# Up products always first with reloads in that order, and the residual stream kept in memory until the end

## What was changed

H is stored to memory (hidden) block by block as the projection produces it. The third unit's down weights go into H's room (`third_w2`) ahead of the stores of the token rows, as soon as H has landed in memory, and no longer behind them; H is read back after the last weight reload, followed by the final norm's weights (gfr), which were loaded ahead of the units before. TensorE does the up product of the next unit ahead of the down product of this one in every unit, and VectorE and GpSimd follow that order. The reloads are issued in the order wa, wb of a unit, then w of the unit before it; the first w reload, which followed wb of its own slot, now follows wa and wb of the next slot.

```diff
@@ -424,6 +424,7 @@
     sqs = at("sqs", 98304, [P, 4, S])
     hA = at("hA", 160960, [P, KD, S])
     h2t = at("h2t", 114688, [P, NCH, D])
+    third_w2 = at("third_w2", 177344, [P, UNIT])
     m0 = SLOTS * 3 * UNIT * 4
     dg = [at("dg0", gf_at[0], [P, S]), at("dg1", gf_at[1], [P, S])]
     Xr = at("Xr", 177344, [P, KD, NCH, P])
@@ -659,9 +660,14 @@
 
         weights = (wa, wb, w2)
 
-        def early(u, k):
-
-            sp.dma_start(weights_at(u, k), weights[k][E0 + u]).then_inc(w_in[u][k], 16)
+        def early(u, k, there=None):
+
+            sp.dma_start(weights_at(u, k) if there is None else there, weights[k][E0 + u]).then_inc(w_in[u][k], 16)
+
+        def h_store(d):
+
+            job_read(sp, ("wo", d))
+            sp.dma_start(hd[:, d, :], H[:, d, :]).then_inc(h_home, 16)
 
         def chosen(j, k, e):
 
@@ -673,41 +679,64 @@
         early(1, 1)
         early(1, 2)
         early(2, 1)
+        for d in range(KD - 2):
+            h_store(d)
         job_full(sp, ("wo", KD - 2))
         early(0, 0)
+        h_store(KD - 2)
         job_full(sp, ("wo", KD - 1))
         early(0, 1)
+        h_store(KD - 1)
         early(1, 0)
         job_full(sp, ("ssq2",))
         early(2, 0)
+        sp.wait_ge(ha_ready, KD)
+        sp.wait_ge(sq7_ready, 1)
+        sp.wait_ge(h_home, 16 * KD)
+        early(2, 2, third_w2[:, :])
         for c in range(NCH):
             job_read(sp, ("h2tr", c))
             sp.dma_start(h2d[c * P:(c + 1) * P, :], h2t[:, c, :]).then_inc(h2_out, 16)
         job_full(sp, ("g2",))
-        for q in range(2):
-            sp.dma_start(gfr[q][:, :], gfin[:, q * S:q * S + S]).then_inc(const_in, 16)
-        sp.wait_ge(h2_out, 16 * NCH)
-        job_full(sp, ("pick", 1))
-        early(2, 2)
         sp.wait_ge(route_done, 3)
         n = sp.value_load(nbk[0:1, 1:2], min_val=1, max_val=MAXU)
-        with sp.Fori(0, ROUNDS) as i:
+        def down_of_previous(i, j, u):
+
+            with sp.If(u <= n):
+                e = sp.value_load(brow[0:1, bass.ds(u - 1, 1)], min_val=0, max_val=NE - 1)
+                sp.wait_ge(y_full[0], i * SLOTS + j)
+                chosen((j - 1) % SLOTS, 2, e)
+
+        with sp.If(SLOTS < n):
+            e = sp.value_load(brow[0:1, SLOTS:SLOTS + 1], min_val=0, max_val=NE - 1)
+            for k in range(2):
+                sp.wait_ge((wa_free, h_full[0])[k], 1)
+                chosen(0, k, e)
+        for j in range(1, SLOTS):
+            with sp.If(SLOTS + j < n):
+                e = sp.value_load(brow[0:1, SLOTS + j:SLOTS + j + 1], min_val=0, max_val=NE - 1)
+                for k in range(2):
+                    sp.wait_ge(w13_free if j == SLOTS - 1 else (wa_free, h_full[0])[k], j + 1)
+                    chosen(j, k, e)
+            down_of_previous(0, j, SLOTS + j)
+        with sp.Fori(1, ROUNDS) as i:
             for j in range(SLOTS):
                 u = i * SLOTS + j + SLOTS
                 with sp.If(u < n):
                     e = sp.value_load(brow[0:1, bass.ds(u, 1)], min_val=0, max_val=NE - 1)
-                    for k in range(3):
-
-                        if k < 2:
-                            sp.wait_ge(w13_free if j == SLOTS - 1 else (wa_free, h_full[0])[k], i * SLOTS + j + 1)
-                        else:
-                            sp.wait_ge(y_full[0], i * SLOTS + j + 1)
+                    for k in range(2):
+                        sp.wait_ge(w13_free if j == SLOTS - 1 else (wa_free, h_full[0])[k], i * SLOTS + j + 1)
                         chosen(j, k, e)
-
+                down_of_previous(i, j, u)
+
+        sp.wait_ge(y_full[0], SLOTS)
+        sp.dma_start(H[:, :, :], hd).then_inc(h_home, 16)
+        for q in range(2):
+            sp.dma_start(gfr[q][:, :], gfin[:, q * S:q * S + S]).then_inc(const_in, 16)
         nh = sp.value_load(nbk[0:1, 0:1], min_val=0, max_val=MAXU)
         for h, last in enumerate((n, nh)):
             sp.wait_ge(y_out[h], last * 16 + 16)
-            sp.sem_inc(rows_home, 1)
+            sp.sem_inc(idx_used, 1)
         for c in range(NCH):
             sp.dma_start(gat[:, :, c, :], ybuf.rearrange("(k c p) n -> p k c n", k=2, p=P)[:, :, c, :]
                          ).then_inc(gat_in[c], 16)
@@ -765,7 +794,7 @@
                 ins = nc.tensor.transpose(AT[h][:, q * P:q * P + P], sg[h][:, q * P:q * P + P], ID)
             ins.then_inc(at_full[h], 1)
 
-        def down(h, j, count, arrived_at):
+        def down(h, j, count, arrived_at, third=False):
 
             pe.wait_ge(at_ready[h], count)
             pe.wait_ge(y_read[h], count)
@@ -774,8 +803,8 @@
                 o = f % 2 * P + f // 2 * HALF
                 for c in range(2):
                     w = f * D + c * S
-                    ins = mm(YB[h][c * HALF:c * HALF + HALF, :], at_[h][:, o:o + HALF], weights_at(j, 2)[:, w:w + S],
-                             f == 0, f == 3)
+                    w2_ = third_w2[:, w:w + S] if third else weights_at(j, 2)[:, w:w + S]
+                    ins = mm(YB[h][c * HALF:c * HALF + HALF, :], at_[h][:, o:o + HALF], w2_, f == 0, f == 3)
             ins.then_inc(y_full[h], 1)
 
         def keep_warm(count):
@@ -1211,7 +1240,7 @@
         tokens_in(0, 1)
         tokens_in(1, 1)
         pe.wait_ge(slot_ready, 1)
-        def unit(i, q, ahead=False):
+        def unit(i, q, ahead=False, third=False):
 
             u, j = i * TRIO + q + 1, (q + 1) % SLOTS
             here, then = i * 48 + 16 * ((q + 1) // SLOTS + 1), i * 48 + 16 * ((q + 2) // SLOTS + 1)
@@ -1224,10 +1253,7 @@
                         up_and_gate(1, j, k + 1, here)
                         tokens_in(1, k + 2)
                 if ahead:
-                    down(0, j, u + 1, here)
-                else:
-                    with pe.If(nh <= k):
-                        down(0, j, u + 1, here)
+                    down(0, j, u + 1, here, third)
                 with pe.If(n > u + 1):
 
                     up_and_gate(0, (j + 1) % SLOTS, u + 2, then, True)
@@ -1238,17 +1264,17 @@
                         act_turn(1, k + 1)
                     with pe.If(n > u + 1):
                         tokens_in(0, u + 1)
+                if heavy:
+                    with pe.If(nh > k):
+                        down(1, j, k + 1, here)
                 if not ahead:
-                    with pe.If(nh > k):
-                        if heavy:
-                            down(1, j, k + 1, here)
-                        down(0, j, u + 1, here)
+                    down(0, j, u + 1, here, third)
 
         def rounds(i):
 
             with pe.If(n > i * TRIO + 1):
                 for q in range(SLOTS):
-                    unit(i, q, i + q == 0)
+                    unit(i, q, i + q == 0, i == 0 and q == 1)
                 with pe.If(n > i * TRIO + SLOTS + 1):
                     for q in range(SLOTS, 2 * SLOTS):
                         unit(i, q)
@@ -1266,6 +1292,7 @@
                                                 unit(late, q)
 
         rounds(0)
+        pe.wait_ge(h_home, 16 * KD + 16)
 
         for c in range(NCH):
             b = 4 + c % 2
@@ -2183,15 +2210,13 @@
                                     silu_times(1, k + 1)
                                     token_columns(1, k + 2)
                             with v.If(u < n):
-                                with v.If(k >= nh):
-                                    rows_out(0, u + 1, u + 1)
                                 with v.If(u + 1 < n):
                                     silu_times(0, u + 2)
                                     token_columns(0, u + 1)
-                                with v.If(k < nh):
-                                    if heavy:
+                                if heavy:
+                                    with v.If(k < nh):
                                         rows_out(1, k + 1, k + 1)
-                                    rows_out(0, u + 1, u + 1)
+                                rows_out(0, u + 1, u + 1)
 
         nine(0)
         with v.Fori(1, MAXU // TRIO) as later:
@@ -2351,15 +2376,13 @@
                                     with g_.If(k < nh):
                                         g_.wait_ge(xt_full[1], k + 2)
                                         gather(1, bass.ds(u * 2 + 4 * SLOTS + 1, 1), k + 3)
-                                with g_.If(k >= nh):
-                                    rows_home_at(0, bass.ds(u * 2, 1), u + 2)
                                 with g_.If(u + 1 < n):
                                     g_.wait_ge(xt_full[0], u + 1)
                                     gather(0, bass.ds(u * 2 + 6, 1), u + 2)
-                                with g_.If(k < nh):
-                                    if heavy:
+                                if heavy:
+                                    with g_.If(k < nh):
                                         rows_home_at(1, bass.ds(u * 2 + 1, 1), k + 2)
-                                    rows_home_at(0, bass.ds(u * 2, 1), u + 2)
```

(6 more changed lines are left out.)

## The computation

```python
def _moe(t, w_router, router_bias, w1, w3, w2):
    idx, wts = _route(t, w_router, router_bias)
    return _expert_ffn(t, idx, wts, w1, w3, w2)
...
    def expert_block(args):
        xb, e = args
        return (jax.nn.silu(xb @ w1[e]) * (xb @ w3[e])) @ w2[e]
```

## Where the time went without the edit

| what | value |
| --- | --- |
| median of 3 runs | 1127.25 us (1124.95 to 1127.71) |
| the profiled execution's own time | 1125.56 us |
| its span in the trace | 1123.7 us |
| TensorE (PE) busy | 1070.4 us, 95% of the span |
| SyncE's hardware queue | 264.68 MB, 58.9% of 16 engines' span |
| chain of waits that ended last | PE 81%, DMA 9%, DVE 5% |
| ering reloads | 28 each of wa, wb and w (3 of each early), 2048 KB a transfer |
| scatter of a unit's rows (expert_rows<-ysb) | x33, 8.1 us to landing (median) |

### Its profile

One profiled execution on the slowest core, in us unless ns is written; L12 is line 12 of the kernel. 1 busy time (PEld: TensorE's weight loads), 2 busy tenths in 40 slices (PEclk: granted clock), 3 DMA queues, 4 the chain that ended last, 5 costly groups with the idle time before them and its releaser, 6 DMA issues.

```text
span 1123.7 us, 16208 instructions
## 1 busy us (share of the span) xinstructions
PE 1070.4 (95%) x5795; PEld 686.0 (61%) x5795; DVE 563.6 (50%) x1007; ACT 321.3 (29%) x563; POOL 175.6 (16%) x255
## 2 busy tenths in 40 slices
PE   6999999999999999999999998999999999998776
PEld 4788888888777778777888875333333333332223
DVE  4778777667776778776644547121121112111114
ACT  4543222226544554432533342000000000000004
POOL 0000020001110324553000100212122222212110
PEclk9999999999999999999999999999999999999999
DMA  9522756640111222332322888999999999999976
GB/s 375 218 94 80 279 181 235 213 170 20 57 57 57 77 75 95 113 113 79 110 94 76 322 342 350 416 421 423 421 426 422 427 423 424 424 425 425 426 333 232
DMA packets 42000, 279.57 MB, mean 249 GB/s; under 512 B 7802, under 2 KB 8186, under 8 KB 30144
## 3 DMA queue, kind: packets, MB, share of 16 engines
q1 hardware_dynamic: 34496, 264.68, 58.9%
q0 software_dynamic: 7424, 13.80, 3.5%
HBM read 273.84 MB, written 13.40 MB: 256 GB/s over the span
## 4 chain that ended last, share of the span: by engine, by line
PE 81%; DMA 9%; DVE 5%; ACT 2%; issue 2%; DVEq 0%; POOL 0%; SPq 0%; ACTq 0%; POOLq 0%
PE psum L725 77%; DMA ering<-in_wb 7%; PE psum L1075 2%; PE psum L741 1%; DMA xr<-token_rows,tabt 1%; PE psum L765 1%; DMA Hx<-in_xT 1%; DVE ring_lo L1612 0%; DVE amx L1899 0%; DVE orow L2218 0%; DVE sc L1888 0%; ACT hcx L1293 0%; ACT ring_hi L1293 0%; ACT E L1293 0%; DVE hclo L1612 0%
## 5 line engine op out<-in xcount | busy, mean ns | idle before, releaser
L725 PE MATMUL psum<-ering,xs 128*64 128x512 f32 x1056 | 234.7, 595 | 11.5 <-DMA ering<-in_wb 6.9
L725 PE MATMUL psum<-Hhi,ring_hi 128*128 128x512 f32 x472 | 188.2, 399 | 0.2
L725 PE MATMUL psum<-Hlo,ring_hi 128*128 128x512 f32 x472 | 185.4, 393 | 0.2 <-DVE Hlo L1612 0.2
L725 PE MATMUL psum<-Hhi,ring_lo 128*128 128x512 f32 x472 | 183.4, 391 | 0.0
L725 PEld LDWEIGHTS psum<-ering,xs 128*64 128x64 f32 x1056 | 74.4, 137 | 154.4 <-issue 140.7
L1612 DVE TENSOR_TENSOR ring_lo<-ring,ring_hi 128x1024 fp32r<-128x1024 f32 x87 | 107.0, 1230 | 100.4 <-ACT ring_hi L1293 99.0
L1612 DVE TENSOR_TENSOR sg<-sg,psum 128x256 f32<-128x256 f32 x66 | 27.8, 421 | 225.7 <-ACT sg L1293 224.6
L725 PE MATMUL psum<-ering,at 128*64 128x512 f32 x528 | 119.5, 598 | 5.5 <-ACT at L1293 5.4
L1293 ACT ACTIVATE ring_hi<-ring 128x1024 fp32r<-128x1024 f32 x87 | 92.2, 1060 | 68.0 <-DMA ring<-in_stream 46.5
L725 PEld LDWEIGHTS psum<-Hhi,ring_hi 128*128 128x128 f32 x472 | 88.9, 188 | 20.2 <-issue 1.0
L725 PEld LDWEIGHTS psum<-Hhi,ring_lo 128*128 128x128 f32 x472 | 88.5, 188 | 19.7
(11 more groups left out here) (358 smaller groups left out, 1420.3 us busy)
## 6 DMA issues: line engine op xcount, KB each, us to landing
ering<-in_w SPq DMA_DIRECT2D x28, 2048.0 KB, 18.0
ering<-in_wb SPq DMA_DIRECT2D x28, 2048.0 KB, 23.7
ering<-in_wa SPq DMA_DIRECT2D x28, 2048.0 KB, 18.5
ring<-in_stream SPq DMA_DIRECT2D x87, 512.0 KB, 4.2
ada_ring<-in_stream SPq DMA_DIRECT2D x32, 512.0 KB, 3.7
ada<-in_adaw SPq DMA_DIRECT2D x4, 2048.0 KB, 10.3
Am<-decay_rows POOLq DMA_DIRECT2D x8, 512.0 KB, 4.3
gat<-expert_rows SPq DMA_DIRECT2D x4, 1024.0 KB, 7.9
```

Of the source, the lines that this page charges most:

```text
L725: return nc.tensor.matmul(out, lhsT, rhs, start=start, stop=stop)
```

## On the chip

Slower: a run takes 0.55% more time than it did.

| kernel | median of its runs | ratio to the kernel before | 95% interval |
| --- | --- | --- | --- |
| before | 1127.24 us (6 runs) | 1 | |
| changed | 1132.6 us (6 runs) | 1.0055 | 1.0042 to 1.0069 |
| changed, once more on another chip | 1130.45 us (before there: 1125.06 us) | 1.0044 | 1.0030 to 1.0057 |

The ratio is the estimate that the interval belongs to; the quotient of the two medians is 1.0048 in both comparisons. The change made the kernel slower by about half a per cent, 5 us. The changed kernel's profiled execution took 1133.79 us, with a span of 1131.9 us against 1123.7 us. That is 1.2 us over its median, while the profiled execution of before was 1.7 us under its own, so this pair of traces shows some 3 us more than the medians do.

A forecast was written before the change was run, and what follows sets the result against it. The prediction took full DMA engines to bound the experts, the end being set by the landing of the last of 75 reloads. It summed its terms to plus 1 us, forecasting 1128.3 us, range 1121 to 1134.

The forecast's parts named there:

- the likeliest case: Whole kernel: time stays within 0.3% of the kernel before, chance 0.43.
- the two terms: Last weights landing perhaps 1 us later, and 0 to 3 us lost at the end to H's reload beside the scatters.
- The step that the third unit's transfer leaves the full stretch, the late w reloads leave some 5 us empty, and the last weights land perhaps 1 us later.: Reloads: 4.9 us transfer moves earlier, waiting reloads leave 3 and 2 us empty; last weights land perhaps 1 us later.
- the two gaps: Early reloads: DMA queue empty from about 704 us and about 724 us, some 3 us and 2 us.
- The step that up first ends TensorE little earlier or later.: Kernel end: only a 3.7 us down product follows the last w, landing about 10 us behind wb; before, 9.6 us followed wb.
- The step that H's read-back beside the last two scatters loses 0 to 3 us.: Kernel end: H's reload and gfr, 6.2 us, share engines with the last two scatters the gather awaits; 0 to 3 us lost.
- the sum of +1 us: Whole kernel: all gains and losses together, plus 1 us against the kernel before.
- The case in which it ends slower: Last two units' scatters queue behind H's reload and early gap is larger, each some 3 us: 1133 us; slower chance 0.30.

## Afterwards

### Why the prediction came near, and what it got too small

The forecast was 1128.3 us, no difference as the likeliest case, with a range from 1121 to 1134 us. Measured were 1132.6 us (ratio 1.0055) and, on another chip, a ratio of 1.0044. The range held and the mechanisms were the ones named, but the likeliest case did not come and the forecast was too low by some 4 us: one term was set too small, and the two terms were then added up to less than their sum.

**The main cause.** Two costs of similar size: the DMA engines run empty at the start of the reloads (the last product begins 1.4 to 1.9 us later, counted from the first reload), and a scatter at the end is slowed by the read-back of H (2.2 to 2.4 us).

The first is an empty DMA queue at the start of the reloads. From 733 us on the 16 DMA engines are full (share 1.00 and more, 424 to 426 GB/s), and at the end TensorE waits for the last weights, so time lost at the start is not made up. The change put the first w reload behind wa and wb of the next slot and the second behind those of the third slot, where TensorE had not yet freed the room. In the first 46 us of the reloads the engines were empty for 6.4 us (share 0.86, before 1.00). The transfer taken out of this stretch did not pay for that. With these two reloads alone put back, everything else as changed, the share was 0.98 and the kernel took 1127.5 us, 0.29 to 0.40% less than the changed kernel.

The second is at the end. With up products first, the last two down products lie 4.9 us apart, and with H read back, the scatter of the first of them shares the engines with up to 2.6 MB of other loads: it took 5.59 us, without the read-back 3.33 us. The rows of the last unit wait for it, since both go through one buffer. From the last product to the gather it took 6.9 to 7.1 us, before 4.69 us. Neither half of the change does this by itself: with the new order alone, H neither stored nor read back, the end took 4.77 us, and with H stored and read back in the old order 4.69 us. Leaving the read-back out of the changed kernel brought 0.28 to 0.39%. With the two reloads put back and the read-back left out together the kernel took 1125.09 us, 0.9993 (0.9977 to 1.0008) of the time before.

The Trainium skill, page "DMA: Bandwidth & Descriptors", section "Issuing engines are not separate DMA queues", says that transfers run on the same 16 DMA engines and interleave, whichever engine started them. The trace agrees: a scatter issued by GpSimd took 5.59 us beside SyncE's read-back and 2.72 us by itself.

**The step that the third unit's transfer leaves the full stretch, the late w reloads leave some 5 us empty, and the last weights land perhaps 1 us later.** Right in kind, and a little too small. By the prediction's own times the two gaps are 3.5 us (704 to 707.48 us) and 3.4 us (724 to 727.35 us), where it put 3 and 2; 6.4 us were empty, and the last down product began 401.4 to 401.8 us after the first reload, before 400.0 us: 1.4 to 1.9 us later, not 1. The two halves of the change, each alone, gave +1.3 us (the order) and -1.2 us (H in memory) in this stretch. Together they gave more than the sum. The shares fit this reason: with the order alone the third unit's transfer still fills part of the gap that the late w reloads leave (0.90), in the changed kernel it no longer does (0.86).

**The step that up first ends TensorE little earlier or later.** Right, and so was the number behind it: the last w was put about 10 us behind the last wb, and by the issues and their times to landing it landed 9.9 us behind (1090.2 and 1100.1 us; before the change 5.3 us, 1088.1 and 1093.4 us). From that landing to the end of the last product it took 4.4 us before and 3.8 us after (1100.1 to 1103.9 us).

**The step that H's read-back beside the last two scatters loses 0 to 3 us.** Right: 2.2 to 2.4 us. But the sum of +1 us took next to nothing of it. This is the step that missed: a term of 1 us and a term of 0 to 3 us were added up to 1 us, where 2.5 us was their middle and 3.8 to 4.1 us their measured size.

**The case in which it ends slower: the scatters queue behind H's reload and the early gap is larger than reckoned, each some 3 us, 1133 us.** These were the two costs, and the time was 1132.6 us; but each measured less than 3 us (2.2 to 2.4 and 1.4 to 1.9 us), so the closeness of the 1133 us is partly luck. A slower outcome had been given a chance of 0.30.

**What the sum did not have.** Of the 5.4 us between the medians, the traces put 4.1 us (first measurement: 1.86 + 2.22) or 3.8 us (second: 1.41 + 2.36) into the stretch from the first reload to the last product and into the end. In the traces the rest lies ahead of the first reload, which was issued at 698.39 us and, in the profile of the second measurement, at 695.22 us, before at 694.15 us. In the first of these profiles TensorE ran at a lower clock there (0.79 of full speed from 668 to 700 us, before 0.95). With the same stores and only the w reloads moved back, the first reload was issued at 693.32 us at a clock of 0.95, so the stores of H need not make it late; whether they pull the clock down now and then stays open. How much the clock could explain on the second chip can be estimated: there a straight line through the 15 executions of the kernel before rises by 0.77 us per 0.001 of mean clock lost, and the mean clock was 0.9940 with the change and 0.9948 without, which makes 0.6 us of the 4.4 us between the means (1130.27 and 1125.83 us). The other 3.8 us are as much as the two costs measure in the trace.

### What to carry to other kernels

In a stretch that is bound by transfers, ask how many transfers are done when the queue first has a backlog. Taking one out ahead of that point gained nothing here, because two others were held back behind waits; issuing those two earlier gave back 3.3 to 4.5 us. A transfer moved "behind everything else" can still run beside the last small transfers that the end waits for: look at which buffer or scatter the end goes through before something large is put there. Two changes of which one costs 0.2% and the other nothing that can be told cost half a per cent together here, so a pair should be timed as a two by two table.

### What the runs showed of the hardware

TensorE's granted clock ahead of the experts differs from one execution to the next. It falls from 2.4 to 1.2 GHz between 669 and 672 us in either kernel, after the long run of 128x512 matmuls has given way, at 665.5 and 666.5 us, to matmuls of 32 and 2 columns. How long it stays there varies. The stretches of the kernel before (the third number from the right is the granted clock):

```profile
666.00:672.00 6.00, 5.43 (x44) 5.26 (x44) 2.52 (x7) 2.67 (x5) 0.00 (x0) 0.93 0.91 339
672.00:678.00 6.00, 5.68 (x33) 4.36 (x31) 5.11 (x27) 4.72 (x5) 0.00 (x0) 0.79 1.01 429
690.00:696.00 6.00, 5.97 (x28) 2.07 (x30) 5.30 (x12) 1.86 (x6) 0.00 (x0) 1.00 0.59 200
```

and the same stretches of the changed kernel:

```profile
666.00:672.00 6.00, 5.97 (x40) 5.75 (x39) 1.62 (x3) 1.34 (x3) 0.00 (x0) 0.77 1.01 421
672.00:678.00 6.00, 5.46 (x26) 5.35 (x27) 3.95 (x18) 3.26 (x5) 0.00 (x0) 0.50 1.03 426
690.00:696.00 6.00, 4.09 (x17) 1.67 (x17) 5.51 (x16) 0.00 (x0) 0.00 (x0) 0.76 0.82 332
```

The kernel before shows such a spread by itself: of 35 executions on one chip, the 7 with a mean clock of 0.996 or more took 1124.6 us on average, the 8 with 0.992 or less 1127.6 us. So a difference of 3 us between two single traces of this kernel shows nothing yet about a change.
